# Reordering the closing normalization of a one-core diffusion step with a mixture of experts

### Which function is being tuned?

```python
def _rmsnorm(x, g):
    xf = x.astype(jnp.float32)
    r = lax.rsqrt(jnp.mean(xf * xf, axis=-1, keepdims=True) + EPS)
    return (xf * r).astype(x.dtype) * g
...
    xs = h[bidx, idx]
    a = jax.nn.silu(jnp.einsum('becd,edf->becf', xs, w_gate)) * jnp.einsum('becd,edf->becf', xs, w_up)
    y = jnp.einsum('becf,efd->becd', a, w_down) * gates[..., None].astype(h.dtype)
    return jnp.zeros_like(h).at[bidx, idx].add(y)
...
    y_prompt = _rmsnorm(xp, g_final)
    y_sample = _rmsnorm(xs, g_final)
```

### Which lines change?

It moves instructions of three engines; none is added, removed or resized. On SyncE the order of the stores of the plain tiles is now 0, 2, 1, 3. On ScalarE the square sums of tiles 0 to 2 stand ahead of the context's SiLU, and both roots and all three scaled tiles ahead of the square sum of `y_l`. On VectorE the first set of factors stands ahead of the context's transposes (`aTc`), and the second set ahead of the scaling of the last expert's latent rows.

```diff
-            for t, signal, value in ((2, fin_ready, 1), (0, fin_scaled, 1), (3, fin_ready, 2), (1, fin_scaled, 2)):
+            for t, signal, value in ((0, fin_scaled, 1), (2, fin_ready, 1), (1, fin_scaled, 2), (3, fin_ready, 2)):
                 sp.wait_ge(signal, value)
                 sp.dma_start(y_sample[0, tile(t), :], x_sb[:, t, :]).then_inc(fin_out, 16)
...
                 if k == E - 1:
-                    final_squares(0, 1)
+                    final_squares(0, 3)
                 act.wait_ge(gu_used, 2 * e + 2)
                 a.activation(in_fours(act_c[64:P, :]), ctx_ps[0:64, :].rearrange("p (q j) -> p j q", j=4), ACT.Silu
                              ).then_inc(silu_ctx, 1)
...
                 if k == E - 1:
                     a.activation(smax[:, 0, 0:1], one_col[:, 0:1], ACT.Sqrt)
-                    final_squares(1, 3)
                     final_root(0, 3)
-                    final_squares(3, NT)
+                    final_squares(3, 4)
+                    final_scaled(0, 0)
+                    final_squares(4, NT)
                     final_root(3, NT)
-                    final_scaled(0, 0)
+                    final_scaled(1, 1)
+                    final_scaled(4, 3)
                     last_square(0)
-                    final_scaled(1, 1)
                     last_sqrt(0)
-                    final_scaled(4, 3)
                     last_square(1)
                     last_sqrt(1)
...
                 dve.wait_ge(act_c_ready, e + 1)
+                if k == E - 1:
+                    dve.wait_ge(froot_ready, 1)
+                    inverse_after(rms, slice(0, 3), rms[:, 0, 0:3], finv_ready)
                 for s in range(2):
                     ins = turned(aTc, act_c, s, 4)
                 ins.then_inc(aTc_ready, 1)
                 if k == 0:
                     tokens(e + 1, k + 1)
                 if k == E - 1:
-                    dve.wait_ge(froot_ready, 1)
-                    inverse_after(rms, slice(0, 3), rms[:, 0, 0:3], finv_ready)
                     finish_third()
+                    dve.wait_ge(froot_ready, 2)
+                    inverse_after(rms, slice(3, NT), rms[:, 0, 3:NT], finv_ready)
                 dve.wait_ge(dl_done, e + 1)
                 if e:
                     dve.wait_ge(y_added, 16 * e)
                 scaled(e, 0).then_inc(yl_ready, 1)
                 if k == E - 1:
                     last_sums(0)
-                    dve.wait_ge(froot_ready, 2)
-                    inverse_after(rms, slice(3, NT), rms[:, 0, 3:NT], finv_ready)
                     finish_fourth()
```

### Where does the old version spend its time?

The page is one execution under the profiler, slowest core; times in us unless marked ns, Lnnn a source line. Parts: engine busy times, 40 slices in busy tenths (PEclk is TensorE's granted clock), DMA queues, the critical chain, the costliest instruction groups (busy, mean ns, idle before and its releaser), DMA issues.

```text
span 854.1 us, 14510 instructions
## 1 busy us (share of the span) xinstructions
PE 831.7 (97%) x6037; PEld 457.1 (54%) x6037; DVE 492.7 (58%) x1197; ACT 236.9 (28%) x466; POOL 63.1 (7%) x73
## 2 busy tenths in 40 slices
PE   6999999999999998999999999999999999999995
PEld 5798899899898876333333333333333333333322
DVE  3676542859366566476546556456456456465436
ACT  5657543544253335020110110110111011011005
POOL 1000000000000003110010011011011011010033
PEclk9999999999999999999999999999999999999998
DMA  9955625352318938999999999999999999999983
GB/s 327 303 204 195 226 73 197 122 187 87 124 49 346 361 124 305 412 408 430 413 410 428 411 410 430 411 411 429 412 409 423 418 410 421 419 411 412 427 347 156
DMA packets 51045, 275.34 MB, mean 322 GB/s; under 512 B 5226, under 2 KB 14542, under 8 KB 38820
## 3 DMA queue, kind: packets, MB, share of 16 engines
q1 hardware_dynamic: 45484, 255.68, 74.3%
q0 software_dynamic: 3968, 13.83, 5.5%
q10 hardware_dynamic: 1528, 4.90, 1.6%
HBM read 260.90 MB, written 13.57 MB: 321 GB/s over the span
## 4 chain that ended last, share of the span: by engine, by line
PE 92%; DVE 3%; ACT 2%; issue 1%; ACTq 0%; POOL 0%; POOLq 0%; DVEq 0%
PE pair L2360 26%; PE pair L1975 17%; PE pair L2386 13%; PE pair L2337 13%; PE pair L2395 7%; PE pair L2213 5%; PE pair L1915 2%; PE pair L2010 2%; PE pair L2022 1%; PE pair L1954 1%; PE pair L1924 1%; PE pair L2133 1%; PE pair L2145 1%; PE pair L2123 1%; PE pair L2141 1%
## 5 line engine op out<-in xcount | busy, mean ns | idle before, releaser
L2360 PE MATMUL pair<-ring,xT 128*64 128x512 f32 x1024 | 224.1, 594 | 0.5 <-ACT xT L1124 0.5
L2360 PEld LDWEIGHTS pair<-ring,xT 128*64 128x64 f32 x1024 | 71.9, 137 | 142.5 <-issue 141.9
L2337 PE MATMUL pair<-ring,xT 128*32 128x512 f32 x1024 | 113.4, 594 | 0.9 <-DVE xT L1749 0.9
L2386 PE MATMUL pair<-ring,aT 128*64 128x512 f32 x512 | 113.4, 595 | 0.6 <-DVE aT L1754 0.6
L1132 ACT ACTIVATE xT<-xT,mod,scale 128x64 f32<-128x64 f32 x120 | 41.4, 427 | 217.0 <-DVE xT L1754 217.0
L1754 DVE STREAM_TRANSPOSE xT<-xs 32x256 f32<-32x256 f32 x180 | 78.3, 435 | 3.0
L1754 DVE STREAM_TRANSPOSE aT<-act_l 32x128 f32<-32x128 f32 x256 | 77.5, 303 | 4.1
L2386 PEld LDWEIGHTS pair<-ring,aT 128*64 128x64 f32 x512 | 35.8, 137 | 77.6 <-issue 77.6
L1975 PE MATMUL pair<-hT_hi,w_hi 128*128 128x320 f32 x320 | 76.0, 319 | 0.0
L2337 PEld LDWEIGHTS pair<-ring,xT 128*32 128x32 f32 x1024 | 31.9, 110 | 80.0 <-issue 80.0
L1975 PE MATMUL pair<-hT_lo,w_hi 128*128 128x320 f32 x320 | 73.1, 310 | 0.0
(11 more groups left out here) (305 smaller groups left out, 937.8 us busy)
## 6 DMA issues: line engine op xcount, KB each, us to landing
ring<-in_w_up SPq DMA_DIRECT2D x32, 2048.0 KB, 28.6
ring<-in_w_down SPq DMA_DIRECT2D x32, 2048.0 KB, 18.8
ring<-in_w_gate SPq DMA_DIRECT2D x31, 2048.0 KB, 24.2
p1w<-in_w_mod SPq DMA_DIRECT2D x8, 2048.0 KB, 8.1
p1w<-in_w_in SPq DMA_DIRECT2D x5, 2048.0 KB, 8.0
p1w<-in_w_mod SPq DMA_DIRECT2D x7, 1024.0 KB, 11.4
x_sb<-in_x_sample SPq DMA_DIRECT2D x8, 512.0 KB, 5.8
p1w<-in_w_out SPq DMA_DIRECT2D x2, 2048.0 KB, 8.5
```

Source lines behind the costliest of these rows:

```text
L2337: ins = mm(ctx_ps[32 * g:32 * g + 32, :], xt[:, 4 * half + j, CAP_L:96], w[:, j, n * 512:(n + 1) * 512], start=half == 0 and j == 0, stop= ...
L2360: ins = mm(ps[64 * n:64 * n + 64, :], xt[:, kk, 0:CAP_L], w[:, j, n * 512:(n + 1) * 512], start=kk == 0, stop=kk == KC - 1)
L2386: ins = mm(y_ps[0][r:r + 64, :], aT[:, j, 64 * fh:64 * fh + 64], wd[:, j, n * 512:(n + 1) * 512], start=fh == 0 and j == 0, stop=fh == 1 a ...
```

### What were the times without the change?

| what | value |
|---|---|
| time, median of 3 runs | 858.14 us |
| time, lowest and highest run | 857.62 and 879.98 us |
| time of the profiled execution | 855.94 us |
| span of the profiled execution | 854.1 us |
| PE busy | 831.7 us (97%) |
| DVE busy | 492.7 us (58%) |
| ACT busy | 236.9 us (28%) |
| POOL busy | 63.1 us (7%) |

### What was predicted before the run?

Two nearly tied paths set the end: TensorE's last down products, y_c and both scatters; or the plain tiles' stores. The second scatter near 849.2 instead of 849.82 gave about 0.6 us less: 857.5 us, range 855.9 to 859.3.

### Did it help?

Change in run time: +0.21%.

The changed kernel takes 858.57 us (median of 22 runs) against 856.58 us of the kernel before (22 runs): the ratio is 1.0021, with a 95% interval of 1.0011 to 1.003, so it is slower by about 1.8 us. The medians are over all runs, while the ratio leaves out one slow run of each kernel (879.98 us before, 3010.8 us after). The loss is far under 2%, but clear of the noise, and on the other side than forecast.

What follows compares the result with a forecast made beforehand.

Steps and rivals of the forecast that it cites:

- a gain of about 0.6 us: At the kernel's end, the second scatter was to start near 849.2 instead of 849.82, about 0.6 us less.
- every instruction keeps its length: In the last 25 us, instructions were only to change places; with VectorE almost gapless, what moves ahead pushes something back.
- The push on y_l by the second factors: On VectorE, four short operations (some 0.8 us with gaps) ahead of y_l; its square starts near 843.4 instead of 842.22.
- TensorE's wait at the small product: Small product at 844.3 instead of 843.10; TensorE waits there and delivers its last context products about 1.2 us later.
- The earlier context store: The last plain store, the context tile, was to be issued about 0.6 us earlier, landing before y_c is done.
- lose 0.4 us to the first root: VectorE, ahead of the aTc transposes, was to wait for the root, near 836.3 instead of 836.61, losing about 0.4 us.
- idle for 0.81 us: Second scatter in the kernel before: read as standing idle 0.81 us until a plain tile's store has landed.
- stay near 847.9: The first scatter's start was to remain near 847.9 despite the later y_l.
- The rival: Late third-tile sums slide root, transposes and y_l another microsecond; second scatter after 850, near 858.8 us; slower by over 2%: 2%.

### Why was the prediction wrong?

Forecast was a gain of about 0.6 us; measured was a loss of about 1.8 us (858.57 against 856.58 us, ratio 1.0021, 1.0011 to 1.003). That 858.57 lies within the stated range of 855.9 to 859.3 says nothing for the mechanism: the forecast of 857.5 us was counted down from the 858.14 us of three runs, and 22 runs put the kernel before at 856.58 us.

**The main cause.** The prediction said that every instruction keeps its length. That step failed. Moved ahead of the aTc transposes, the first factors run beside GpSimd's fourth multiply, and the second of their four instructions stood still until that multiply had ended: 2.07 us instead of 0.16. VectorE has no slack there, so y_l, the small product, y_c and both scatters slid. With GpSimd's fourth multiply held until the factors are done, and nothing else taken from the change, the instruction took 0.16 us and the kernel 856.45 us, the time of the kernel before (ratio 1.0001, 0.9988 to 1.0014). With the multiply done twice in the old order, so that it lies over the factors there, the same instruction took 2.27 us and the kernel 858.93 us (ratio 1.0025, 1.0013 to 1.0038).

**What was right.** The push on y_l by the second factors and TensorE's wait at the small product are there as forecast, and the kernel with the multiply held back shows them without the long instruction. Set on the clock of the kernel before by the last SiLU (0.15 us added), its square sum of y_l starts at 843.51 (forecast 843.4), the small product at 844.38 (844.3) and y_c at 845.37 (845.3). The earlier context store is there too: issued 15.74 us after the SiLU, before 16.39 us; forecast was 0.6 us earlier. One term was small: VectorE was to lose 0.4 us to the first root, and it waited 0.66 us. In the changed kernel itself the root came even earlier than forecast (835.67 against 836.3, before 836.61, less the 0.58 us by which that execution came later to the SiLU).

**The term that was missing.** The gain of 0.6 us was to come from the second scatter, which stood idle for 0.81 us in the kernel before; the prediction read this as time until a store had landed, to be had once the store came earlier. It was not. That store, issued at 845.19 with 3.8 us to its landing, had landed at about 849.0, when the first scatter ended (849.01); the scatter started 0.8 us behind the release. The same time follows when the rows themselves are the last wait. In all four kernels with ScalarE's new order the first scatter starts 0.85 us after y_l is done and the second 0.88 to 0.90 us after y_c is done (with the multiply held back y_l is done at 847.67 and its scatter starts at 848.52, y_c at 849.13 and its scatter at 850.03). By the prediction's own figures y_c was done near 849.0; an estimate with 0.9 us more puts the second scatter near 849.9, not 849.2, and nothing is gained on the 849.82 of the kernel before. The first scatter could not stay near 847.9 either: in the kernel before y_l was done at 846.57, and what the scatter waited for was the last latent store, which landed at about 847.7 (issued at 844.0, 3.7 us); 1.2 us later y_l is done only at 847.77. So even without the long instruction there was no gain: with the multiply held back the second scatter starts 21.38 us after the SiLU, in the kernel before 21.02 us (profiled executions), and the times are the same. No run takes the time behind the release away by itself.

**The rival.** The one way to a slower kernel that the prediction named was late sums of the third tile, with a time near 858.8 us. The number comes close to the measured 858.57 us, but by luck: the sums were not late (the tile's square sum started at 832.48 on the clock of before; the changed kernel waited 1.01 us for it and the root was early all the same). The slide of root, transposes and y_l was much as described, but what started it was GpSimd.

**Undoing half the change does not give the time back.** With the first factors put back behind the transposes the kernel took 858.19 us, with both sets put back 857.8 us, both slower than before. There the factors come late for ScalarE (in the second of the two kernels GpSimd's multiply held them for another 0.40 us), which in the new order has its first scaled tile, the last square sum and the second root in a row behind them, and the square sum of y_l after that. The new order needs early factors, and early factors meet GpSimd unless its fourth multiply is made to wait.

### What carries over to other kernels?

Before a short VectorE instruction is moved forward, look at what GpSimd is doing at the new place: here an instruction of 0.16 us cost 1.9 us, all that was left of GpSimd's running multiply. Look for a row whose mean has grown while its shape has not, and set its end beside the ends of other engines' rows. And before idle time ahead of a scatter is counted as a wait to be saved, look when its last wait really ended: here 0.8 to 0.9 us came behind the release, whether a store or the scatter's own rows ended it, and rows that came later took back what an earlier store could give.

### What did the runs show of the hardware?

An instruction of VectorE with two tensor inputs in SBUF stood still until a running multiply of GpSimd had ended, and ended 0.01 to 0.02 us after it in three kernels: at 838.91 against 838.89 in the changed kernel, at 841.99 against 841.97 with the multiply done twice, and at 839.84 against 839.83 with only ScalarE's and SyncE's part of the change, where about 0.55 us of the multiply were left. Each time the multiply had started first. The instruction has only 128x3 elements; other sizes were not tried. Beside the same multiplies a reciprocal (0.18 us), transposes (2.51 us for eight) and a product with one input in PSUM (0.69 us) took what they take elsewhere.

This is what the Trainium skill states on the page "SBUF — State Buffer", section "Who interferes with whom": "A DVE instruction with two SBUF inputs contends with a GpSimd instruction that reads SBUF", and of the shared port pair that "it's an exclusive lock" and that "Issue order, not op shape, decides who blocks." The three ends above agree with it, and so do the instructions that were not held; that the place of the second input alone decides was not tried here by itself.

The wait of a scatter on GpSimd is the other thing that the runs show: 0.80 us from the end of the wait for y_l to the start of the first scatter in the changed kernel, and about 0.8 us from the landing of the context tile's store to the start of the second in the kernel before. It is not the same for every wait: in the kernel before the first scatter started only about 0.3 us after the last latent store had landed (847.7 and 847.99). Why is open.
